# FFN2's weight casts in 40 pieces beside FFN1, the first queries beside the first scans, the masks loaded ahead

## The edit

GpSimd's 16 cast DMAs become 40 smaller ones, from a generator; one is issued behind each of six stores of the side work, for passes 0 to 6. The masks get a place of their own and are loaded before the last store round. TensorE does the first SSM product before the first queries' products, and VectorE does each query head's last step behind a scan.

```diff
@@ pe_prog
+        pe_ssm_z(pe, 0)
         for step_ in qp_steps(ORD[0]):
             pe_beside(pe, ring_b, step_)
         after(pe, "A")
-        pe_ssm_z(pe, 0)
+        pe.wait_ge(*dve_made.ge("Qr", ORD[0], 3))
@@ dve_prog
-        for step_ in qp_steps(ORD[0]):
-            dve_beside(dve, ring_b, step_)
+        dve_beside(dve, ring_b, ("rope", ORD[0]))
         after(dve, "A")
         dve_ssm_udo(dve, 0)
         dve.wait_ge(*dma("ssm_t0").ge("all"))
         for q4 in range(4):
             dve_ssm_scan(dve, 0, q4)
+            dve_beside(dve, ring_b, ("Q", ORD[0], q4))
@@ pool_post, behind the stores
+            if st in ("cqst", "krst", "ust", "knst", "vst", "rkst") and c < 7:
+                step(w2)
@@ pool_prog
+        w2 = w2_pieces(pool)
         for c in range(8):
             if c == 7:
                 pool.wait_ge(*pe_made.ge("down", 7, 7))
+                pool.dma_start(out=amask, in_=amask_d).then_inc(*dma("amask").inc(0))
                 pool.dma_start(out=w_uq, in_=kp(W["w_uq"])).then_inc(*dma("w_uq").inc(0))
-            for _ in pool_post(pool, c):
+            for _ in pool_post(pool, c, w2):
                 pass
         pool.wait_ge(*dve_made.ge("yall", 3, L - 1))
-        pool.dma_start(out=amask, in_=amask_d).then_inc(*dma("amask").inc(0))
         pool.dma_start(out=w_glu, in_=kp(W["w_glu"])).then_inc(*dma("w_glu").inc(0))
-        pool.wait_ge(*dma("Vv1").ge("all"))
-        for q in range(8):
-            pool_w2(pool, q)
@@
-    def pool_w2(pool, q):
-        cols = slice((q % 4) * 2 * DFF, (q % 4 + 1) * 2 * DFF)
-        src, dst = ((W["ffn2_wg"], WgB[1]), (W["ffn2_wu"], WuB[1]))[q // 4]
-        pool.dma_start(out=dst[:, cols], in_=src[:, cols]).then_inc(*dma("w2").inc("all"))
-        pool.dma_start(out=WdB[1][:, q, :, :], in_=W["ffn2_wd"][:, q, :, :]).then_inc(*dma("w2").inc("all"))
+    def w2_pieces(pool):
+        cols = 8 * DFF // 16
+        for q in range(16):
+            for src, dst in ((W["ffn2_wg"], WgB[1]), (W["ffn2_wu"], WuB[1])):
+                pool.dma_start(out=dst[:, q * cols:(q + 1) * cols], in_=src[:, q * cols:(q + 1) * cols]).then_inc(*dma("w2").inc("all"))
+                yield
+            if q % 2:
+                d = q // 2
+                pool.dma_start(out=WdB[1][:, d, :, :], in_=W["ffn2_wd"][:, d, :, :]).then_inc(*dma("w2").inc("all"))
+                yield
```

More of the change, by code:

```diff
@@ L380, in build @@
     udo_1 = A.alloc([128, 8, L, 16], BF16)
+    amask = A.alloc([128, 8, 128], BF16)
     assert A.sp <= sp_X
@@ L409, in build @@
     Vv1 = A.alloc([128, 16, 512], BF16)
-    amask = A.alloc([128, 8, 128], BF16)
     PT_c = A.alloc([128, 6, 512], BF16)
@@ L1841, in kp, with pool_post @@
         return ap.rearrange("(k p) f -> p k f", p=128)
-    def pool_post(pool, c):
+    def pool_post(pool, c, w2):
         own = slice(c * 256, (c + 1) * 256)
@@ L1895, in pool_prog @@
                 pool.wait_ge(*pe_made.ge("down", 7, 7))
+                pool.dma_start(out=amask, in_=amask_d).then_inc(*dma("amask").inc(0))
                 pool.dma_start(out=w_uq, in_=kp(W["w_uq"])).then_inc(*dma("w_uq").inc(0))
-            for _ in pool_post(pool, c):
+            for _ in pool_post(pool, c, w2):
                 pass
+        assert not step(w2)
         pool.wait_ge(*dve_made.ge("yall", 3, L - 1))
-        pool.dma_start(out=amask, in_=amask_d).then_inc(*dma("amask").inc(0))
         pool.dma_start(out=w_glu, in_=kp(W["w_glu"])).then_inc(*dma("w_glu").inc(0))
-        pool.wait_ge(*dma("Vv1").ge("all"))
-        for q in range(8):
-            pool_w2(pool, q)
         for step_ in BESIDE + om_steps(ORD[3]):
```

## The computation

```python
# x: 4 x 4096 x 1024, D_FF = 2752, one layer, inputs in float32
x = x + 0.5 * swiglu(rms_norm(x, ffn1_norm), ffn1_w_gate, ffn1_w_up, ffn1_w_down)
proj = rms_norm(x, mix_norm) @ w_in
c_q_in, c_kv_in, k_r, u = jnp.split(proj, IN_SPLITS, axis=-1)
y_mla = mla_mixer(c_q_in, c_kv_in, k_r, ...)   # 4 heads, causal, q and k normalised, rope
y_ssm = s5_mixer(u, ...)                       # linear recurrence over the sequence, gelu, gate w_glu
y = concat([rms_norm(y_mla), rms_norm(y_ssm)])
x = x + y @ w_o
x = x + memory_cross_attention(rms_norm(x), mem, ...)
x = x + 0.5 * swiglu(rms_norm(x, ffn2_norm), ffn2_w_gate, ffn2_w_up, ffn2_w_down)
```

## The kernel as it stood

| | |
|---|---|
| median of three runs | 2985.91 us (2978.43, 2985.91, 3300.79) |
| profiled execution | 3008.1 us, slowest core's span 3006.5 us |
| spans of the eight cores | 2953.9 to 3006.5 us |
| PE / DVE / ACT / POOL busy | 78% / 36% / 33% / 4% |
| chain that ended last | PE 62%, DVE 14%, ACT 10%, issue 7%, DMA 5% |
| software DMA queue (q0) | 76.62 MB, 14.0% of 16 engines |
| hardware DMA queue (q1) | 271.35 MB, 27.3% of 16 engines |

### Profiler output for the unedited kernel

The page is one execution under the profiler, slowest core; times in us unless marked ns, Lnnn a source line. Parts: engine busy times, 40 slices in busy tenths (PEclk is TensorE's granted clock), DMA queues, the critical chain, the costliest instruction groups (busy, mean ns, idle before and its releaser), DMA issues.

```text
span 3006.5 us, 35227 instructions; the slowest of 8 cores (2953.9 to 3006.5 us)
## 1 busy us (share of the span) xinstructions
PE 2341.2 (78%) x11633; PEld 1037.4 (35%) x11828; DVE 1073.0 (36%) x2259; ACT 987.2 (33%) x1516; POOL 111.9 (4%) x132
## 2 busy tenths in 40 slices
PE   3646899899998999999546575788467977967998
PEld 1223344344343444444224232334123333423343
DVE  1677443434334424241469232322222212222111
ACT  2322332323242323232310264677234205114110
POOL 0000000000000000000000110100000000000000
PEclk9878999999999999999757787899779989988887
DMA  9986444444443534433262697040402252341242
GB/s 210 205 174 159 139 137 147 153 144 152 151 160 106 180 114 154 140 111 117 89 203 86 116 115 110 16 71 1 140 0 90 69 176 77 115 142 66 90 165 76
DMA packets 129982, 365.96 MB, mean 122 GB/s; under 512 B 35856, under 2 KB 50448, under 8 KB 124944
## 3 DMA queue, kind: packets, MB, share of 16 engines
q1 hardware_dynamic: 102608, 271.35, 27.3%
q0 software_dynamic: 24256, 76.62, 14.0%
q10 hardware_dynamic: 2944, 15.73, 1.5%
HBM read 341.32 MB, written 84.48 MB: 142 GB/s over the span
## 4 chain that ended last, share of the span: by engine, by line
PE 62%; DVE 14%; ACT 10%; issue 7%; DMA 5%; DVEq 1%; POOL 0%; ACTq 0%; SPq 0%; another core or an unknown queue 0%; POOLq 0%
PE pb L577 35%; PE pb L605 16%; ACT arena L920 3%; PE pb L571 3%; DVE arena L1252 2%; PE pb L809 2%; PE pb L810 2%; DMA ysD<-arena 2%; PE pb L792 2%; DMA arena<-ysD 1%; PE pb L791 1%; DMA arena<-xT 1%; ACT L928 1%; ACT arena L943 1%; DVE arena L1491 1%
## 5 line engine op out<-in xcount | busy, mean ns | idle before, releaser
L577 PE MATMUL pb<-arena 128*128 128x512 bf16 (+1 forms) x5698 | 1361.7, 398 | 209.1 <-DMA arena<-ysD 67.0
L577 PEld LDWEIGHTS pb<-arena 128*128 128x128 bf16 (+1 forms) x5808 | 587.5, 102 | 960.3 <-issue 404.9
L605 PE MATMUL pb<-arena 128*128 128x512 bf16 (+1 forms) x2065 | 493.7, 392 | 4.4 <-issue 1.9
L1300 DVE TENSOR_TENSOR arena<-pb,arena 128x512 bf16<-128x512 f32 (+1 forms) x264 | 181.9, 690 | 694.4 <-PE pb L577 417.6
L943 ACT ACTIVATE arena<-pb 128x512 f32<-128x512 f32 (+1 forms) x264 | 156.1, 596 | 726.5 <-PE pb L577 624.3
L605 PEld LDWEIGHTS pb<-arena 128*128 128x128 bf16 x2112 | 203.7, 100 | 296.4 <-issue 119.1
L1227 ACT ACTIVATE arena<-pb,arena 128x512 bf16<-128x512 f32 (+3 forms) x320 | 192.1, 620 | 104.8 <-PE pb L792 96.1
L1252 DVE SCALAR_TENSOR_TENSOR arena<-arena 128x512 bf16<-128x512 f32 (+1 forms) x272 | 180.3, 713 | 116.4 <-ACT arena L931 79.9
L571 PE MATMUL pb<-arena 128*128 128x512 bf16 (+2 forms) x280 | 88.5, 433 | 161.3 <-ACT arena L920 148.3
L1305 DVE SCALAR_TENSOR_TENSOR arena<-pb,arena 128x512 f32<-128x512 f32 x96 | 66.4, 691 | 397.5 <-PE pb L605 396.5
L809 PE MATMUL pb<-arena 128*128 128x512 bf16 (+3 forms) x308 | 114.1, 370 | 117.7 <-DVE arena L1767 59.9
(11 more groups left out here) (199 smaller groups left out, 1506.6 us busy)
## 6 DMA issues: line engine op xcount, KB each, us to landing
arena<-WdB SPq DMA_DIRECT2D x88, 704.0 KB, 5.2
arena<-WgB SPq DMA_DIRECT2D x110, 512.0 KB, 5.1
arena<-WuB SPq DMA_DIRECT2D x110, 512.0 KB, 6.1
arena<-xT SPq DMA_DIRECT2D x8, 2048.0 KB, 14.8
x1D<-arena POOLq DMA_DIRECT2D x8, 1024.0 KB, 10.2
arena<-x1D SPq DMA_DIRECT2D x4, 2048.0 KB, 13.7
outT<-arena POOLq DMA_DIRECT2D x4, 2048.0 KB, 7.5
arena<-ffn_wd POOLq DMA_DIRECT2D x8, 704.0 KB, 12.1
```

The source lines that it names most:

```text
L577: x = pe.matmul(out, lhsT=lhsT, rhs=rhs, start=i == 0, stop=i == n - 1)
L605: x = pe.matmul(po, lhsT=wds[0:fsz(f), s, f, :], rhs=actT[0:fsz(f), f, :], start=f == 0, stop=f == NF - 1)
L1300: dve.tensor_tensor(out=actT[0:fs, f, :], in0=psum[ring.bank("up", p, f)][0:fs, :], in1=silt[0:fs, f % 2, :], op=ALU.mult).then_inc(*dve_m ...
```

## Expected

The prediction took VectorE's serial order to bound the mixer's head, a store behind the casts attention, and TensorE FFN1. It summed 15 + 33 + 5 - 10 = 43 us off 2986, about 2942 us, range 2908 to 2975.

## On the chip

Run time went down by 0.86%.

The changed kernel takes 2964.59 us (median of 20 runs) where the kernel before takes 2999.58 (median of 20); the ratio is 0.9914, with a 95% interval of 0.9886 to 0.9941. Of 2985.91 us that is 26 us, not 43. The profiled execution after took 2988.54 us, of 2902.9 to 2987.0 us by core; the other runs that the ratio rests on took 2949.25 to 2969.27 us, so this profile shows more of the loss than is usual. The medians are of all runs, some of which have one die at a lower clock; the ratios leave those out, one experiment has no ratio for that reason, and the profile of another is read on its undisturbed die.

What follows compares the result with a forecast made beforehand.

Steps and rivals of the forecast that it cites:

- the price in FFN1: In FFN1, casts raise the DMA share from about 0.4 to 0.6, mostly hidden by three-deep weights; cost 10 us.
- strongest rival: In FFN1, pieces bunched behind four stores delay weight loads, 10 us in each of seven passes; 3003 us, no separate chance.
- The queries: In the mixer's head, interleaving first queries and scans on VectorE ends the stretch near 1547 instead of 1562; 15 us off.
- The SSM store: In attention, without casts the store VectorE awaits for 35.0 us should land in a few us; about 33 us off.
- 5 more: In attention, a few us more from the clock, 0.75 to 0.80 there; 5 us in the sum.
- the wait for the query loads: In attention, this wait of 27.1 us stays, since the casts begin only behind those loads.

## Review

### Why the prediction was wrong

**The main cause of the measured outcome.** The change won 57 us behind FFN1 (medians over the cores) and lost some 30 inside it. The loss comes from where the cast pieces were issued. Behind the last stores of a pass, four pieces and three stores fall within 23 us, just as the 2 MB input tile of the next pass stands ahead of the weights in their queue. That tile then landed in 27.5 us instead of 10.7 and the last weights of the pass in 20 instead of 4.5, and TensorE waited 11 to 44 us for weights over the seven passes, where before it waited for none. With the same pieces spread over the pass those waits were at most 0.9 us, FFN1 ended at 1433 us in the middle, as in the kernel before, and the ratio to the kernel before was 0.985 instead of 0.9914. Of 2985.91 us that is 45 us won instead of 26.

**The step that failed was the price in FFN1.** The prediction reasoned that the DMA share would rise from about 0.4 to 0.6, that "the weights are three deep, so most is hidden", and counted 10 us. The share did rise, from 0.43 or 0.44 to 0.50 to 0.56 in a pass, a little less than forecast, since the casts had been charged with the whole software queue (20.9% of 925 us), of which 4.4% stayed there without them; but that is a mean over the pass, and in the 40 us of the bunch it was 0.98 to 1.01. The measured price was 32 us on the middle core. On the four cores whose clock stayed up in FFN1 (cores 2 to 5) it was nothing on one core of each pair (1434 and 1430 us) and some 30 us on the other (1469 and 1460), where the kernel before ends FFN1 at 1424 to 1438 us on such cores. The prediction had named this very mechanism as its strongest rival, bunches behind four stores that make each pass's weight load late, at 10 us in each of seven passes and 3003 us in all, but gave it no term in the sum; the mechanism came, at about half that price. The trace before already showed the next input's load and the four stores within 30 us of each other (on core 7 the load is issued at 869.6 us, the last store at 898.8).

**Most of the slowest core's loss is not shown to be the change's.** In the profile after, FFN1 ended at 1510 us on core 7, 78 us later than on that core before. Over its seven passes TensorE was busy 1086 us instead of 1036, and idle for the rest, 109 us instead of 82. So 50 of the 77 us of these passes are slower matmuls, 47 of them in three passes at a granted clock of 0.87 to 0.88, where core 7 of the kernel before shows 0.96 to 0.99. This lower clock, 0.81 for a stretch, came on both cores of a pair at once, and in kernels without casts in FFN1 too: in the kernel before on cores 2 and 3 in the second pass and on cores 0 and 1 near the end (0.81 from 2790 to 2960 us, 0.97 to 0.99 on the others), and with the pieces put back into attention on all cores in the second pass and on cores 0 and 1 in the seventh. In the pass shown it was there before the bunch was issued. What starts it stays open. What is shown is that, with only the place of the pieces changed, the waits went, and with them about 19 us of the time (0.9914 to 0.985).

**The queries were right, a little undersized.** 15 us were forecast from running the first queries beside the first scans (13 by its own figures: 39 us of VectorE work from 1510 end at 1549, not 1547, where the kernel before ends at 1562). The head lost 30 us and the SSM gained 9, the four query steps of 2 us and more each that now lie between its first scans (7.9 us from scan to scan instead of 5.7): 21 us net. With only the queries and masks changed the ratio was 0.9915, as large a gain as that of the whole change.

**The SSM store: near in size by luck, and not for the stated reason.** 33 us and 5 more were forecast from taking the casts away from the store that VectorE waited 35.0 us for. The store now lands in 3.3 us and attention lost 30 us, but the wait did not go to nothing: at the same place VectorE now waits 10.5 us for ScalarE, which the prediction did not name, so the store gave some 24 us. The other 5 or 6 came from the wait for the query loads, which the prediction had stay: it fell from 23.4 to 27.1 us to 20.4 to 21.3. The 6 us of the stage behind attention are not shown to come from the casts; with the 16 large casts in attention and everything else changed that stage was as short, 124.5 us.

Nor did the casts have to leave. With the kernel before and only the cut into 40 pieces, the wait fell to 13.1 us and attention from 439 to 417 us; with the 16 large casts in attention and everything else changed, the wait was 30.9 us and attention 436. With no cast in attention and the pieces spread over FFN1, attention took 416 us, 1 us less than with the cut alone. So 22 of the 30 us come with the cut into pieces. The whole kernel says the same: with queries and masks changed and the 40 pieces in attention the ratio was 0.9883 (0.984 to 0.9925), which cannot be told from the 0.985 (0.9832 to 0.9868) with the pieces spread over FFN1. That moving the casts gains anything over cutting them is not shown.

The packets of the cast queue were 2.8 KB on average instead of 6.2. By the Trainium skill, "DMA: Bandwidth & Descriptors", section "Queues, rings and completion order", each DMA engine goes round its queues and drains a whole packet from one before it turns to the next. By that rule a store on another queue would get its turn sooner when the casts' packets are smaller. The two waits agree with it in direction; whether the packets that the profile counts are the ones the page means, and whether it is their size or the order of the pieces, which the cut also changed, no run here tells.

**The rest of the sum.** The masks were counted as nothing. No run changes them alone, but with the 40 pieces in attention it took 418 us with masks and queries changed and 417 without. The sum of the prediction with the measured terms, 21 + 30 + 6 - 32, is 25 us, near the 26 measured. Part of that is chance: the terms are medians over the cores of one profile, and the time is that of the slowest core. With no price in FFN1 the sum is 57, and the kernel with the pieces spread won 45; 7 of the missing 12 us are in attention, 416 instead of 409.

### What to carry to other kernels

Traffic that is to hide beside other work is priced by the DMA share of the 20 or 30 us in which it is issued, not by the mean over the stage: look in the timeline for what else is due there, above all a large load that stands in the same queue ahead of the one that TensorE needs next. Tie such background transfers to progress in the quiet part of the stage rather than to the events that already issue stores. And when a short store waits behind a long transfer on another queue, try the transfer in smaller pieces at the same place before moving it: here that alone took 22 us off attention, where moving it as well took 23 to 30.

### What the runs showed of the hardware

The loss fell unevenly on the two cores of a pair. In the changed kernel's profile the spans were 2922.0 and 2952.9, 2940.0 and 2904.1, 2933.9 and 2902.9, 2972.3 and 2987.0 us: 31, 36, 31 and 15 us apart, where the kernel before had 5 to 16. The other runs show the same: over the 14 runs in the ratio the two cores of a pair were 15 to 39 us apart, 30 in the middle, and so they were when only the casts and masks were changed (15 to 38 us, 30 in the middle); with the pieces spread or put back into attention it was 2 to 18 us, some 14 in the middle. Which core of a pair is the later one changes from run to run. The Trainium skill, "HBM Reference", section "Specifications (TRN2)", says that the two cores of a domain share its bandwidth. That rule does not say why one core should lose more than the other, and no run here had one core of a pair alone, so what makes the loss uneven is not shown.

The same staggering seems to have helped later. With the cores of a pair some 30 us apart, the wait for the query loads at attention's start was 20.4 to 21.3 us and attention took 409 us, and with only the casts and masks changed it was 20.3 to 21.4 and 408; with FFN1 ending within 4 to 8 us on the cores of a pair, in the kernel with the pieces spread, it was 22.0 to 28.2 us and attention took 416, though none of these kernels casts anything there. This was read from the traces and not tested by itself.

The granted clock fell by the pair. Where it stood at 0.81 for a stretch of FFN1, it did so on both cores of a pair together, and not always on the other pair of their die: in the kernel after, from 800 to 925 us, cores 6 and 7 show 0.81 and cores 4 and 5 0.99 and 0.96.
